# GLA branch: three weight loads split in eighths, gate products moved one unit later, four PSUM banks for the first gate groups

### Which function is being tuned?

```python
# one layer; S = 2048 tokens, D = 1024, per core one batch element
h = rmsnorm(x, g_in);  proj = h @ w_in            # split into c_q, c_kv, k_r, z_mla, q_g, k_g, v_g, a_lr, z_gla, gates
o_mla = mla_attention(q, k, v_mla)                # causal, 8 heads
y_mla = (o_mla * silu(z_mla)) @ w_proj_mla        # "zm": the first branch's gate product
log_a = log_sigmoid(a_lr @ w_gla_gate + b) / 16
o_gla = gla_chunked(q_g, k_g, v_g, log_a)         # 4 heads, a state carried from chunk to chunk
y_gla = (rmsnorm(o_gla, g_gla) * silu(z_gla)) @ w_proj_gla      # "zg": the second branch's gate
merged = sigmoid(gate_mla) * y_mla + sigmoid(gate_gla) * y_gla
out = rmsnorm(x + merged @ w_out, g_final)
```

### What was edited?

The loads of `zm`, `wpm` and `gm0` are each split into eight column slices; slices of `zm` are issued at units 1 to 8, of `wpm` at units 9 to 16, of `gm0` at units 24 to 31 (before: `zm` and `wpm` whole, ahead of unit 0, `gm0` whole at unit 28). VectorE's product for a `zm` group becomes a step of its own, `zmul`, placed one unit later, behind the state update of `st1`. The first four groups take the banks 7, 1, 5 and 6 in place of 7, 1, 7 and 1.

```diff
@@ order_gla
+    late = []
     for i in range(2 * NT + 6):
         if done < len(groups):
             out.append(groups[done])
+            if groups[done][0] == "zm":
+                late.append(("zmul",) + groups[done][1:])
             done += 1
...
         if 0 <= i - 1 < 2 * NT:
             out.append(("st1", i - 1))
+        if len(late) > 1 or (late and i > 2 * NT):
+            out.append(late.pop(0))
...
-    return out + groups[done:]
+    out += late
+    for g in groups[done:]:
+        out += [g, ("zmul",) + g[1:]]
+    return out
@@ banks
-            B.take(st, (7, 1)[n_z % 2])
+            B.take(st, (7, 1, 5, 6)[n_z] if n_z < 4 else (7, 1)[n_z % 2])
@@ loads
-    def load(name, slot, after, kcn=8):
-        n_loads[slot] += 1
+    def load(name, slot, after, kcn=8, parts=1):
+        n_loads[slot] += parts
...
-    load("zm", 0, ("vg", NT - 1, 0))
-    load("wpm", 1, ("vg", NT - 1, 1), 4)
-    load("gm0", 2, ("zg", 3, 3))
+    load("zm", 0, ("vg", NT - 1, 0), parts=8)
+    load("wpm", 1, ("vg", NT - 1, 1), 4, parts=8)
+    load("gm0", 2, ("zg", 3, 3), parts=8)
@@ pool_program
+        def load_part(name, k):
+            slot, _, _, dst, src, after = W[name]
+            e.wait_ge(*full(after))
+            cols = slice(512 * k, 512 * (k + 1))
+            engine.dma_start(out=dst[:, cols], in_=src[:, cols]).then_inc(d_slot[slot], 16)
...
-        load_slot("zm")
-        load_slot("wpm")
         for u in range(2 * NT):
             ss = ss4[u % 4]
-            if u == 28:
-                load_slot("gm0")
+            if 1 <= u < 9:
+                load_part("zm", u - 1)
+            elif 9 <= u < 17:
+                load_part("wpm", u - 9)
+            elif u >= 24:
+                load_part("gm0", u - 24)
             e.wait_ge(a_oss, 2 * u + 2)
@@ dve_program
-            if st[0] == "zm":
+            if st[0] == "zmul":
                 _, m, c = st
-                evacuated(st)
+                evacuated(("zm", m, c))
                 sl = oT[:, m, c * 512:(c + 1) * 512]
                 TT(out=sl, in0=sl, in1=zu[n_zm % 3], op=ALU.mult).then_inc(v_zm, 1)
```

### What did one profiled run look like?

The page is one execution under the profiler, slowest core; times in us unless marked ns, Lnnn a source line. Parts: engine busy times, 40 slices in busy tenths (PEclk is TensorE's granted clock), DMA queues, the critical chain, the costliest instruction groups (busy, mean ns, idle before and its releaser), DMA issues.

```text
span 762.3 us, 12033 instructions; the slowest of 8 cores (753.6 to 762.3 us)
## 1 busy us (share of the span) xinstructions
PE 714.1 (94%) x3704; PEld 342.3 (45%) x3704; DVE 387.4 (51%) x628; ACT 438.0 (57%) x781; POOL 61.9 (8%) x153
## 2 busy tenths in 40 slices
PE   3979998999999999999998999899999999999996
PEld 2534444444444444433334555344444444444442
DVE  6856654655355131366655988523222333233676
ACT  5777578788888798666665777522222111111544
POOL 5312010000000000000002333210000000000000
PEclk9999999999999999999999999999999999999999
DMA  8946081000000000600053554789210200000696
GB/s 206 251 131 118 9 130 21 1 15 1 1 15 1 1 1 1 110 2 0 1 101 52 73 85 88 116 162 198 54 39 6 50 2 1 0 1 1 218 308 247
DMA packets 37759, 53.71 MB, mean 70 GB/s; under 512 B 27569, under 2 KB 28081, under 8 KB 35650
## 3 DMA queue, kind: packets, MB, share of 16 engines
q1 hardware_dynamic: 34386, 33.48, 17.0%
q0 software_dynamic: 3312, 19.47, 14.9%
HBM read 56.28 MB, written 8.39 MB: 85 GB/s over the span
## 4 chain that ended last, share of the span: by engine, by line
PE 74%; ACT 7%; issue 7%; DVE 5%; DMA 5%; POOL 1%; DVEq 0%; ACTq 0%; SPq 0%; POOLq 0%
PE psum L994 15%; PE psum L920 7%; PE psum L1004 7%; PE psum L989 7%; PE psum L890 6%; PE psum L936 6%; PE psum L908 6%; PE psum L823 5%; PE psum L983 4%; PE psum L786 3%; DMA arena<-x 2%; PE psum L927 2%; ACT arena L1102 2%; DMA arena<-arena 2%; PE psum L801 1%
## 5 line engine op out<-in xcount | busy, mean ns | idle before, releaser
L1102 ACT ACTIVATE arena<-psum 128x1024 bf16<-128x1024 f32 (+1 forms) x160 | 145.8, 934 | 30.4 <-PE psum L890 15.4
L1196 ACT ACTIVATE arena<-psum 128x512 f32<-128x512 f32 x64 | 38.2, 597 | 155.3 <-PE psum L994 155.3
L994 PE MATMUL psum<-arena 128*128 128x512 bf16 x512 | 121.0, 379 | 0.0
L936 PE MATMUL psum<-arena 128*128 128x512 bf16 x384 | 90.3, 384 | 1.3 <-ACT arena L1158 1.3
L890 PE MATMUL psum<-arena 96*128 96x512 bf16 (+1 forms) x320 | 89.1, 347 | 2.2 <-ACT arena L1102 2.0
L908 PE MATMUL psum<-arena 128*128 128x512 bf16 (+1 forms) x320 | 84.7, 346 | 5.1 <-DVE arena L1390 5.0
L994 PEld LDWEIGHTS psum<-arena 128*128 128x128 bf16 x512 | 50.0, 98 | 60.7 <-issue 0.5
L823 PE MATMUL psum<-arena 128*128 128x512 bf16 x256 | 74.1, 378 | 0.8 <-ACT arena L1030 0.4
L989 PE MATMUL psum<-arena 128*128 128x512 bf16 x256 | 60.5, 379 | 0.0
L920 PE MATMUL psum<-arena 128*128 128x512 bf16 x256 | 58.2, 380 | 0.4 <-DVE arena L1321 0.4
L1495 DVE SCALAR_TENSOR_TENSOR arena<-arena,psum 128x512 bf16<-128x512 f32 x32 | 22.0, 688 | 70.8 <-ACT arena L1196 70.8
(11 more groups left out here) (150 smaller groups left out, 1001.0 us busy)
## 6 DMA issues: line engine op xcount, KB each, us to landing
arena<-x SPq DMA_DIRECT2D x32, 512.0 KB, 8.5
arena<-w_blocks POOLq DMA_DIRECT2D x16, 1024.0 KB, 10.8
out<-arena SPq DMA_DIRECT2D x15, 512.0 KB, 4.0
arena<-w_cq POOLq DMA_DIRECT2D x3, 256.0 KB, 14.2
arena<-arena SPq DMA_DIRECT2D x12, 64.0 KB, 2.3
arena<-w_uq POOLq DMA_DIRECT2D x1, 576.0 KB, 10.7
arena<-w_ckv POOLq DMA_DIRECT2D x1, 512.0 KB, 22.2
arena<-w_ukv POOLq DMA_DIRECT2D x1, 512.0 KB, 15.3
```

What stands on the lines that cost most here:

```text
L936: mm = engine.matmul(bank(b), lhsT=w[:, kc, (m % 4) * 128:(m % 4 + 1) * 128], rhs=hT[:, kc, c * 512:(c + 1) * 512], start=(kc == 0), stop= ...
L994: mm = engine.matmul(bank(b), lhsT=wg[:, kc, cols], rhs=hT[:, kc, sl], start=(kc == 0), stop=(kc == 7))
L1102: engine.activation(out=PT[u % NPT][:, :, n0:512], in_=bank2(b)[:, :, n0:512], func=AF.Exp, scale=SCALE).then_inc(B.drained[b], 1)
L1196: engine.activation(out=yt[n % 2], in_=bank(b), func=AF.Tanh, scale=0.5).then_inc(B.drained[b], 1)
```

### How fast was the old version?

| | |
|---|---|
| time, median of 3 | 760.86 us (760.44 to 761.4) |
| the profiled execution's own time | 763.82 us |
| its span on core 4, the slowest, shown below | 762.3 us |
| spans of the other cores | 753.6 to 758.3 us |
| core 4: PE busy | 714.1 us (94%) |
| core 4: DVE, ACT, POOL busy | 387.4, 438.0, 61.9 us |
| core 4, 420 to 440 us (8 units with zg groups): PE, DVE, ACT, POOL busy of 20 us | 20.00, 18.19, 15.75, 7.14 us |
| core 4, 392 to 416 us: granted clock | 0.93 |
| cores 0 to 3 and 5 to 7, the same stretch | 1.00 |
| GpSimd's issues of the zm and wpm loads | at 386.75 and 389.63 us |

### Did it help?

The edit saved 0.51% of the run time.

The changed kernel takes 756.63 us (median of 4 runs, 756.45 to 758.18) beside 760.73 us for the kernel before on the same chip: a ratio of 0.9949, 95% interval [0.9932, 0.9967], so about 4 us faster.

The account below looks back on a forecast made before the run. TensorE was taken to bound the kernel; gains at both ends of GLA of 10.0 us (core 4) or 6.8 us (like core 0), less allowances of 1 and 0.5 us, gave about 8 us: 753 us, range 749.5 to 757 us.

Parts of the forecast that it names:

- TensorE bounds the stage: GLA stage: TensorE, busy 94% of the span and gapless mid-stage, can win only its idle time at both ends.
- The start: Start of GLA wins: bank wait 1.3 us, key-tile wait 1.2 to 2.8 us, core 4's lowered clock 1.6 us.
- The end: End of GLA: gate product one unit later stops delaying the scores' mask on VectorE, winning TensorE 4.3 us.
- the allowance: Taken off the gain: 1 us for waits from slices beside other transposes, 0.5 us for what stays at the end.
- The sum: Both ends of GLA together: 10.0 us won on core 4, 6.8 us on a core like core 0.
- The feared side: Slices slow transposes through 24 units, TensorE loses some 0.5 us in each, 12 us more: 763 us; slower 0.06.

### Why was the prediction right on the side, and too high in the gain?

The main cause of the measured outcome has two parts. The change freed about 9 us at the two ends of GLA: with `gm1` as well, a weight block of the stage MERGE, issued later, the changed kernel takes 752.74 us, a ratio of 0.9882 to the kernel before. As it was built it won 4 us, 756.63 us, since GpSimd issued that block, 1 MB, whole and 1.2 us ahead of the last transpose of the outputs. That transpose then took 9.1 to 11.7 us, where it takes 4.4 to 5.6 us with `gm1` issued later. The steps of VectorE and ScalarE that stand in order behind it stopped TensorE for 1.5 to 4.1 us on all cores, and on five of them the granted clock fell behind that wait (0.83 to 0.91 from 490 to 510 us).

The time lies 0.4 us inside the stated range of 749.5 to 757 us. The wait that took half of the gain was not foreseen; the width of the range covered it.

- **TensorE bounds the stage, and only its idle time at the two ends can be won: right.** The waits that were named (1.3 us for a bank, 1.2 to 2.8 us for the first transposed key tile, 4.3 us for the mask of the scores) are gone in the changed kernel, but for 0.7 us for the mask on core 6, and GLA became shorter by 3.8 us on the mean of the cores. The middle still has no gap on core 3: TensorE is busy for 53.93 of 54 us from 416 to 470 us, though the DMA share there rose from 0.46 to 0.91 beside the slices.
- **The start (bank wait 1.3 us, first transpose 1.2 to 2.8 us, clock 1.6 us): right.** In the changed kernel the first transposed tile lands 2.5 us after its issue, and the granted clock is 1.00 from 392 to 416 us, on every core. With `zm` and `wpm` loaded whole again and the rest of the change kept, it took 10.11 us on core 0, TensorE waited 2.0 to 4.0 us for it, eight matmuls behind it took 3.41 us on core 0, and the kernel 760.09 us. The freed bank takes nothing off this by itself: TensorE then only comes earlier to the same late transpose (2.0 to 4.0 us of wait at the start, against 2.5 to 4.2 us for bank and transpose together in the kernel before). The slices make the gain.
- **The end (4.3 us of waits for the mask): the mechanism was right, but in this kernel it won nothing that can be measured.** With the products put back in place the kernel took 757.86 us, ratio 0.9951, the same as the whole change: the waits for the mask came back (3.9 to 5.1 us), and the new wait among the last gate groups fell to at most 1.4 us, though the last transpose still took 10.2 to 11.8 us.
- **The step that failed is the allowance: 1 us for waits that the slices bring beside the other transposes, and 0.5 us for what stays at the end.** In its place the changed kernel measured 1.5 to 4.1 us of wait at the end, and on core 3 another 2.6 us of lowered clock, 6.7 us in all. The slices beside the other transposes did not bring it: it came from the whole block `gm1` beside the last one. I read the end by TensorE's waits alone, and the transpose of the last outputs does not stand there, since TensorE hardly waited for what hangs on it (0.4 us at most). But VectorE did wait: on core 3 of the kernel before, 5.6 us for that transpose, and 0.2 us with `gm1` issued later in that kernel. The late chain fitted under TensorE's remaining groups as long as TensorE was held up by the mask. When it was not, TensorE came to the last groups sooner, with one product more behind the transpose; no run tells these two apart.
- **The sum itself was good.** Foreseen were 6.8 to 10.0 us by core, before allowances; with `gm1` out of the way the kernel gains 1.18%, 9.0 us, and GLA is 7.7 us shorter on the mean of the cores. A control shows that this is the change's own gain: the same move of `gm1` in the kernel before gives 761.7 us, ratio 1.0004.
- **The feared side, that the slices slow the transposes through 24 units and TensorE loses 12 us, did not come.** The transposes did get slower, a median of 4.2 us against 3.1 us on core 3 from 416 to 470 us, but TensorE did not wait for them there. Whole, `gm0` costs more than in slices: loaded whole in the changed kernel it makes 765.79 us, slower than before, and TensorE waits 8.6 to 14.4 us for ScalarE on four of the cores.

On the transposes beside a load, the Trainium skill, "DMA: Bandwidth & Descriptors", section "Queues, rings and completion order", says that each DMA engine takes turns between the queues packet by packet, and that a semaphore's increment lands only after every earlier write of that engine, across its queues. The trace agrees that a load of GpSimd's queue delays the completion of SyncE's transpose: the last transpose landed 0.9 to 1.0 us behind `gm1` on all cores, 11.7 us after its issue on core 3. No run here tells shared time on the engines from the order of the increments.

On the clock, the Trainium skill, "TensorE: Matmul & The Clock Gate", Part 1, says that throttled is the default and activity releases it. The trace agrees in that the clock fell behind an idle TensorE: the granted 0.53 and 0.62 on core 3, a mix of the levels 1.2 and 2.4 GHz, follow a wait of 4.1 us. It did not fall behind every wait: core 1 kept 1.00 after 3.2 us, core 6 fell to 0.91 after 3.1 us (490 to 510 us).

### What carries over to other kernels?

A large load and a small transfer that a chain waits for should not be issued together: cut the load into slices beside the work, or issue it when the small transfers are done. Before a wait is taken off the engine that sets the time, read the waits of the others in the same stretch as well: one that was covered comes out when the engine gets there sooner, and here it took more than half of the gain. Ask of each load when it is needed, not only when its slot is free.

### What was not expected of the hardware?

How long the last transpose took beside a load followed from when the load landed. In the kernel before, in the changed kernel, and in it with the products put back or with `zm` and `wpm` loaded whole, the last transpose landed 0.9 to 1.0 us behind `gm1` on all eight cores, whether it was issued 1.2 us or up to 3.6 us behind that load.

A load that is issued later can hold a transpose as well. With `gm0` whole in the changed kernel, `gm1` was issued 1.2 us behind the transpose before the last. On the four cores where `gm0` was then in flight for another 2.7 to 2.9 us, that transpose landed within 0.1 us of `gm1`, 18.0 to 23.6 us after its issue; on the other four it took 4.2 to 7.7 us. Why the first block decides this is not shown.

In the middle of the stage, slices of 128 KB beside 16 units, landing in 3.7 us each (median on core 3), cost TensorE no wait on that core.
